# A two-layer, two-model float32 kernel on one core: ring of the transposed inputs, waits per pair of tiles, order of the first transfers

### What does this kernel compute?

```python
def first_block(x, ...):                      # mixer1(l), mixture(l)
    h = x
    for l in range(2):
        h = h + hybrid_mixer(rms_norm(h, attn_norm[l]), ...)        # norm @ w_in ... @ w_o
        h = h + hierarchical_moe(rms_norm(h, ffn_norm[l]), ...)     # 32 experts, top 2
    return rms_norm(h, final_norm)

# then two layers of a second model               # mixer2(l)
    # x @ w_in -> conv branch, two attentions, gates; three branch projections,
    # merged and projected; layer norm; feed forward of width 4096 with squared relu; layer norm
```

### Which lines change?

1. `turn_split` takes its banks from the ring v of four, without a wait between the pairs; VectorE frees each bank once `xT_lo` of the pair is written.
2. The products wait, tile by tile, for the pair that they read (`split_up_to`), and no longer for all four; the same holds for the four splits of `mT` in `mixer2`.
3. In the first `mixer1` ScalarE does `turned_hi` ahead of its first rounding of weights (`begin`), and VectorE copies the gain vectors after the two sums of squares.
4. `x` is the first transfer; positions, biases, lambda rows and router weights are sent after the first two slabs.

```diff
--- before.py
+++ after.py
@@ -426,17 +426,22 @@
 
                 pe.wait_ge(xs_ready, n_xs.up())
                 for b in range(nk // 2):
-                    bank = bank_a()
-                    if b >= 2:
-                        pe.wait_ge(xT_lo, n_lo.n + b - 1)
+                    bank = bank_v()
                     for kk in range(2):
                         for t in range(TT):
                             k = 2 * b + kk
                             last = nc.tensor.transpose(bank[:, kk * SEQ + t * P:kk * SEQ + (t + 1) * P],
                                                        src[:, t, k * P:(k + 1) * P], ident)
-                    last.then_inc(a_full, 1)
-                    turn_banks.append((na.n, bank))
-                pe.wait_ge(xT_lo, n_lo.up(nk // 2))
+                    last.then_inc(v_full, 1)
+                    turn_banks.append((nv.n, bank))
+                    split_pair[b] = n_lo.up()
+
+            split_pair = {}
+
+            def split_up_to(k):
+
+                if k // 2 in split_pair:
+                    pe.wait_ge(xT_lo, split_pair.pop(k // 2))
 
             def split_slab(kt, n, by_column):
 
@@ -479,6 +484,7 @@
                         if f == 0:
                             bank = bank_a() if ring is a_full else bank_v()
                         for k in range(kt):
+                            split_up_to(k0 + k)
                             last = mm3(bank[:, f * SEQ:(f + 1) * SEQ], both(w, ALL, k, slice(m * P, (m + 1) * P)),
                                        both(xT, ALL, k0 + k, ALL), k == 0, k == kt - 1)
                     if f == 1:
@@ -496,7 +502,7 @@
                     w = half_weights(KD // 2, 256)
                     for t in range(TT):
                         for k in range(KD // 2):
-
+                            split_up_to(i * KD // 2 + k)
                             last = mm3(bank[:, t * 256:(t + 1) * 256],
                                        both(xT, ALL, i * KD // 2 + k, slice(t * P, (t + 1) * P)), both(w, ALL, k, ALL),
                                        i == 0 and t == 0 and k == 0, i == 1 and k == KD // 2 - 1)
@@ -578,6 +584,7 @@
                     w = half_weights(KD // 2, n)
                     for t in range(TT):
                         for k in range(KD // 2):
+                            split_up_to((i % 2) * KD // 2 + k)
                             last = mm3(banks[t][:, 0:256] if i < 2 else banks[t][:, 256:TAIL],
                                        both(xT, ALL, (i % 2) * KD // 2 + k, slice(t * P, (t + 1) * P)),
                                        both(w, ALL, k, ALL), i == 0 and k == 0, i % 2 == 1 and k == KD // 2 - 1)
@@ -875,7 +882,8 @@
                 turn_split(oc, KD)
                 for i in range(4):
                     features(v_full, 4, 512, 4 * (i // 2))
-                pe.wait_ge(xT_lo, n_lo.up(4))
+                for i in range(4):
+                    split_pair[i] = n_lo.up()
                 for _ in range(4):
                     tokens()
                 turn_split(x, KD)
@@ -963,8 +971,7 @@
 
                 for b in range(nk // 2):
                     n, bank = turn_banks[n_turn.up() - 1]
-                    na.up()
-                    act.wait_ge(a_full, n)
+                    act.wait_ge(v_full, n)
                     for kk in range(2):
                         k = 2 * b + kk
                         g = gain(k)
@@ -973,7 +980,6 @@
                         else:
                             last = f(xT[0][:, k, :], two(bank)[:, kk, :], ACT.Copy, scale=g)
                     last.then_inc(xT_hi, 1)
-                    act.sem_inc(a_free, 1)
 
             def turned(nk, gain):
 
@@ -1025,8 +1031,12 @@
                 f(lam, lam, ACT.Exp).then_inc(lam_exp, 1)
 
             def mixer1(l):
-                begin(8)
-                turned_hi(KD, lambda k: vec("attn_norm", KD * l + k))
+                if l == 0:
+                    turned_hi(KD, lambda k: vec("attn_norm", KD * l + k))
+                    begin(8)
+                else:
+                    begin(8)
+                    turned_hi(KD, lambda k: vec("attn_norm", KD * l + k))
                 if l == 0:
                     sines_and_lambda()
                 slab_evac()
@@ -1258,13 +1268,12 @@
                     last = v_.tensor_scalar(xs[:, t, :], x[:, t, :], rstd[:, t:t + 1], None, ALU.mult)
                 return last
 
-            n_turn, n_hi = Tally(), Tally()
+            n_hi = Tally()
 
             def turned_lo(nk, gain):
 
                 for b in range(nk // 2):
-                    n, bank = turn_banks[n_turn.up() - 1]
-                    ve.wait_ge(a_full, n)
+                    bank = bank_v()
                     ve.wait_ge(xT_hi, n_hi.up())
                     for kk in range(2):
                         k = 2 * b + kk
@@ -1276,6 +1285,7 @@
                             v_.scalar_tensor_tensor(xT[1][:, k, :], y, g, xT[0][:, k, :].bitcast(F32), ALU.mult,
                                                     ALU.subtract)
                     ve.drain().then_inc(xT_lo, 1)
+                    ve.sem_inc(v_free, 1)
 
             def split_lo(src, k, n):
 
@@ -1414,7 +1424,9 @@
             def mixer1(l):
                 if l == 0:
                     for t in range(TT):
-                        squares(t, 0, D, xs[:, t, :])
+                        squares(t, 0, D, part(r3, 2048 + t * D, D))
+                    v_.tensor_copy(vecs, bank_v()).then_inc(v_free, 1)
+                    ve.drain().then_inc(vecs_ready, 1)
                 rms_scale(2 if l else 1)
                 normed().then_inc(xs_ready, 1)
                 turned_lo(KD, lambda k: vec("attn_norm", KD * l + k))
@@ -1818,8 +1830,6 @@
 
             ve.sem_inc(v_free, 4)
             ve.sem_inc(o_free, 2)
-            v_.tensor_copy(vecs, bank_v()).then_inc(v_free, 1)
-            ve.drain().then_inc(vecs_ready, 1)
             ve.wait_ge(x_in, 16)
             for l in range(DEPTH):
                 mixer1(l)
@@ -1848,16 +1858,19 @@
 
         @block.sync
         def _(sp):
+            sp.dma_start(x[:, :, :], io["x"][0].rearrange("(t p) d -> p t d", p=P)).then_inc(x_in, 16)
             sp.dma_start(cst[:, :], io["consts"]).then_inc(const_in, 16)
             sp.dma_start(xs[:, 0, 0:VEC_ROWS].rearrange("p (a n) -> p a n", n=P),
                          io["vectors"].rearrange("(a p) n -> p a n", p=P)).then_inc(vec_rows_in, 16)
-            sp.dma_start(x[:, :, :], io["x"][0].rearrange("(t p) d -> p t d", p=P)).then_inc(x_in, 16)
-            sp.dma_start(pos_i, io["positions"][0].partition_broadcast(P)).then_inc(small_in, 16)
-            sp.dma_start(b_f[:, :], io["b_f"].rearrange("l h -> (l h)").partition_broadcast(P)).then_inc(small_in, 16)
-            for i, n in enumerate(("lam_q1_2", "lam_k1_2", "lam_q2_2", "lam_k2_2")):
-                sp.dma_start(lam_rows[:, i, :],
-                             io[n].rearrange("l h -> (l h)").partition_broadcast(P)).then_inc(small_in, 16)
-            sp.dma_start(routew[:, :, :], io["route_w"][0].rearrange("p (k n) -> p k n", k=KD)).then_inc(routew_in, 16)
+
+            def small_inputs():
+                sp.dma_start(pos_i, io["positions"][0].partition_broadcast(P)).then_inc(small_in, 16)
+                sp.dma_start(b_f[:, :], io["b_f"].rearrange("l h -> (l h)").partition_broadcast(P)).then_inc(small_in, 16)
+                for i, n in enumerate(("lam_q1_2", "lam_k1_2", "lam_q2_2", "lam_k2_2")):
+                    sp.dma_start(lam_rows[:, i, :],
+                                 io[n].rearrange("l h -> (l h)").partition_broadcast(P)).then_inc(small_in, 16)
+                sp.dma_start(routew[:, :, :],
+                             io["route_w"][0].rearrange("p (k n) -> p k n", k=KD)).then_inc(routew_in, 16)
 
             def experts(l, c, pair):
 
@@ -1908,6 +1921,8 @@
                     continue
                 src, n = item
                 q = static.up() - 1
+                if q == 2:
+                    small_inputs()
                 if after_experts and q == after_experts["q"] + SLABS:
                     m = moe[after_experts["l"]]
                     sp.wait_ge(m["pe_done"], 1)
```

### Where does the old version spend its time?

One profiled execution on the slowest core, in us unless ns is written; L12 is line 12 of the kernel. 1 busy time (PEld: TensorE's weight loads), 2 busy tenths in 40 slices (PEclk: granted clock), 3 DMA queues, 4 the chain that ended last, 5 costly groups with the idle time before them and its releaser, 6 DMA issues.

```text
span 2003.0 us, 29372 instructions
## 1 busy us (share of the span) xinstructions
PE 1678.8 (84%) x11444; PEld 1388.0 (69%) x11444; DVE 732.0 (37%) x1557; ACT 678.7 (34%) x1147; POOL 795.7 (40%) x332
## 2 busy tenths in 40 slices
PE   5986788787987697777989888798969898779896
PEld 5876544345967543443988877797869788779885
DVE  4364311103454411003594333413338734432143
ACT  3342111112343211111436643354433465325442
POOL 3303000002403000001874547587847644548784
PEclk9968799998977799998999979899979998879998
DMA  6202499994302399995442225354524422244450
GB/s 233 95 1 110 192 421 422 422 422 187 111 0 91 162 415 422 422 422 236 169 169 106 105 85 210 111 177 166 190 104 170 147 105 106 86 178 174 163 189 22
DMA packets 55905, 386.55 MB, mean 193 GB/s; under 512 B 6256, under 2 KB 7664, under 8 KB 10480
## 3 DMA queue, kind: packets, MB, share of 16 engines
q1 hardware_dynamic: 55792, 385.01, 49.4%
HBM read 383.94 MB, written 1.05 MB: 192 GB/s over the span
## 4 chain that ended last, share of the span: by engine, by line
PE 57%; DMA 16%; DVE 11%; PEld 4%; issue 4%; DVEq 3%; ACT 3%; POOL 1%; SPq 1%; PEldq 0%; ACTq 0%
DMA r<-in_w_up 15%; PE ps_a L462 7%; PE ps_a L463 7%; PE ps_a L464 7%; PE ps_v L462 6%; PE ps_v L463 5%; PE ps_v L464 5%; PE ps_a L763 5%; PE ps_o L548 3%; DVE ps_o L1700 2%; PE ps_o L788 1%; PE ps_v L813 1%; PEld ps_v L462 1%; PEld ps_v L463 1%; PEld ps_v L464 1%
## 5 line engine op out<-in xcount | busy, mean ns | idle before, releaser
L1846 POOL TENSOR_TENSOR w_lo<-slabs,w_hi 128x1024 fp32r<-128x1024 f32 x328 | 795.5, 2433 | 1183.9 <-ACT w_hi L942 1182.5
L942 ACT CAST w_hi<-slabs 128x1024 fp32r<-128x1024 f32 x328 | 341.1, 1044 | 412.0 <-PE ps_v L464 284.9
L462 PE MATMUL ps_a<-xT_hi,w_hi 128*128 128x256 f32 (+1 forms) x1360 | 394.4, 290 | 12.2 <-DVEq L1278 6.5
L463 PE MATMUL ps_a<-xT_lo,w_hi 128*128 128x256 f32 (+1 forms) x1360 | 388.6, 286 | 0.0
L464 PE MATMUL ps_a<-xT_hi,w_lo 128*128 128x256 f32 (+1 forms) x1360 | 388.2, 285 | 0.0
L462 PEld LDWEIGHTS ps_a<-xT_hi,w_hi 128*128 128x128 f32 (+1 forms) x1360 | 264.7, 195 | 18.3 <-DVEq L1278 8.1
L462 PE MATMUL ps_v<-w_hi,xT_hi 128*128 128x256 f32 (+2 forms) x768 | 251.5, 327 | 30.6 <-DVE xT_lo L1283 22.9
L463 PEld LDWEIGHTS ps_a<-xT_lo,w_hi 128*128 128x128 f32 (+1 forms) x1360 | 264.6, 195 | 2.1 <-issue 2.0
L464 PEld LDWEIGHTS ps_a<-xT_hi,w_lo 128*128 128x128 f32 (+1 forms) x1360 | 264.5, 194 | 0.0
L463 PE MATMUL ps_v<-w_lo,xT_hi 128*128 128x256 f32 (+2 forms) x768 | 249.8, 325 | 0.0
L464 PE MATMUL ps_v<-w_hi,xT_lo 128*128 128x256 f32 (+2 forms) x768 | 249.4, 325 | 0.0
(11 more groups left out here) (257 smaller groups left out, 2407.6 us busy)
## 6 DMA issues: line engine op xcount, KB each, us to landing
slabs<-in_weights SPq DMA_DIRECT2D x162, 1024.0 KB, 4.8
slabs<-in_w_gate SPq DMA_DIRECT2D x40, 1024.0 KB, 20.0
slabs<-in_w_up SPq DMA_DIRECT2D x40, 1024.0 KB, 22.1
r<-in_w_down SPq DMA_DIRECT2D x40, 1024.0 KB, 25.4
r<-in_w_gate SPq DMA_DIRECT2D x24, 1024.0 KB, 22.9
r<-in_w_up SPq DMA_DIRECT2D x16, 1024.0 KB, 24.9
slabs<-in_w_down SPq DMA_DIRECT2D x16, 1024.0 KB, 18.1
xs<-in_w_up SPq DMA_DIRECT2D x8, 1024.0 KB, 26.0
```

The source lines that it names most:

```text
L462: mm(o, w[0], y[0], start=start, stop=False, skip_group_check=True)
L463: mm(o, w[0], y[1], start=False, stop=False, skip_group_check=True)
L942: nc.scalar.copy(w_hi[:, j % STAGES, 0:n].rearrange("p (k n) -> p k n", n=src.shape[2]), src).then_inc(hi_ready, 1)
L1846: nc.gpsimd.tensor_tensor(lo, src, hi.bitcast(F32), ALU.subtract).then_inc(lo_ready, 1)
```

### What were the times without the change?

| | us |
|---|---|
| median of 3 runs | 2006.34 (2004.54 to 2006.44) |
| the profiled execution | 2004.81 |
| its span in the trace | 2003.0 |
| TensorE busy (matmul) | 1678.8, 84% |
| GpSimd busy | 795.7, 40% |
| VectorE busy | 732.0, 37% |
| ScalarE busy | 678.7, 34% |
| mean granted TensorE clock | 0.908 of full |

### What was expected?

TensorE was taken to idle in turns, which nothing overlaps. Gains of 24 us (turns), 6 (mT splits), 3 (start) and 11 (clock) sum to 44 us, less 3 us for other limits: 1965 us, range 1951 to 1979 us.

### Did it help?

Faster: a run takes 2.3% less time than it did.

| | before | after |
|---|---|---|
| median, us | 2005.44 (4 runs, 1998.66 to 2006.44) | 1957.70 (4 runs, 1956.21 to 1958.22) |
| ratio, 95% interval | | 0.9774 (0.9756 to 0.9792) |
| profiled execution / its span, us | 2004.81 / 2003.0 | 1958.22 / 1956.4 |
| TensorE busy, us | 1678.8 | 1657.3 |
| mean granted TensorE clock | 0.908 | 0.925 |

A forecast was written before the change was run, and what follows sets the result against it.

The forecast's parts named there:

- Waits of nine turns: Turns of mixer1 and mixer2 behind the first: transposes run without a gap; three gain 3.1 us each, six 2.5 us: 24 us.
- The wait for the second pair: In mixer1, which takes two banks of one ring at once, the second pair gates the first product, at about 4.1 us.
- The clock: Products after a turn: without the two gaps the clock rises earlier, estimated at 1.2 us for each of nine turns: 11 us.
- The splits of mT: The four splits hold TensorE for 3.86 us; waiting for one gives about 2.9 us per layer: 6 us.
- The start: Program start: ScalarE turns without waiting for the first slab until 17.58 us; chain ends near 24.5, not 27.51 us: 3 us.
- The deduction of 3 us for other limits: Taken off the 44 us sum for places where weights or VectorE become the limit: 3 us.

### Why was the prediction right in sum and wrong at the start?

The forecast was 1965 us, in a range from 1951 to 1979; 1957.7 us was measured. The main cause of the gain is that TensorE hardly idles inside a turn any more (3.6 us in nine turns, where it was 27.5 us), with the clock that this brings. A turn is the sixteen transposes of one activation and what lies between them and the first product. With the turn change alone (four banks, waits pair by pair) and the old start the kernel took 1958.1 us, the time of the whole change.

- **Waits of nine turns, forecast 24 us: right cause, too small.** From first transpose to first product the nine took 61.6 us before and 30.8 us after. The forecast took the 1.97 us of eight transposes twice and came to 4.1 us for a turn; it is 3.3 us in eight of the nine, as the next matmul is issued before the last transpose has drained. The wait for the second pair that it foresaw in mixer1 shows in one of the three turns there (4.4 us, of them 0.9 us idle). Both halves are needed: four banks alone gave 5.8 us, waits per pair alone 23.5 us, both 47.9 us.
- **The clock, forecast 11 us: right in size.** It was put at 1.2 us for each turn, an estimate with no row behind it; it came to 1.3 us. The products behind the nine turns ran 35.7 us at the lower level before and 8.6 us after. A product follows the last after 0.213 us at 1.2 GHz and 0.12 us at 2.4 GHz, so 27.1 us less of it give 27.1 x (1 - 0.12 / 0.213) = 11.8 us. The kernel before, with its waits kept and only filled by useless transposes, took 1990.9 us against 2004.7 us: the clock alone is worth 11 to 18 us. One turn that no idle time precedes shows it best: before, its first eight transposes ran at the upper clock (1.03 us), TensorE waited 2.17 us, and the products ran at the lower clock for 3.4 us; after, all sixteen took 1.91 us, the one wait left was 1.35 us, and the granted clock stayed at the upper level. In another turn, behind 13.9 us of idle time in both kernels, TensorE starts low: before, idling inside the turn kept the granted clock at 0.50 through the 10 us from 1468.5 us; after, the stretch that answers to it (from 1439.3 us) showed 0.76. The Trainium skill, "TensorE: Matmul & The Clock Gate", section "What's actually happening", says that the default state is throttled and activity releases the throttle; the filled gaps bear that out.
- **The splits of mT, forecast 6 us: 3.4 us.** The wait went from 6.13 to 4.42 us in each layer. One split was taken to cost a quarter of four, but the first takes 2.05 us and the others 0.68 us each: it starts at 1196.66 us while GpSimd subtracts until 1198.16 us, and ends 0.55 us after that. This size is the term that was wrong. In the trace of the kernel after, all 28 splits of 128x512 that started while GpSimd subtracted took 2.05 to 2.48 us and ended 0.55 us behind its subtraction; the other 12 took 0.68 us. The Trainium skill, "SBUF — State Buffer", section "SBUF: two separate sides", describes a port pair that a VectorE operation with two SBUF inputs and a GpSimd operation that reads SBUF hold exclusively, so that the later one waits. The trace agrees by these 0.55 us; no run here took the subtraction away.
- **The start, forecast 3 us faster: this step failed.** It was to come from the new order: ScalarE turns before it rounds, and `x` is sent first. The first product did come at 24.2 us, as forecast, in place of 27.5 us, but luck was in it: with the turn change alone and the old start it came at 24.6 us, with the new start alone at 26.1 us. And the forecast stopped there. TensorE reads three half slabs of weights and then needs the fourth, and ScalarE rounds that one (GpSimd then makes its low part) only behind two sines that wait for VectorE's angles. Before, the fourth half was ready at 39.50 us and TensorE took it at 39.56 us, with no slack. VectorE started the angles 4.4 us earlier but ended them 0.5 us earlier, as its first three operations took 4.8 us, beside GpSimd's subtractions, and not 0.9 us.

  So TensorE reached the fourth half 0.5 us earlier only, after 3.3 us of idle time; its clock fell to 0.50 for some 9 us behind that, and the second turn began 4.3 us later than before. The turn change alone meets the same wait (2.8 us), and so does the new start alone (2.8 us).

  With the new start alone the kernel took 2009.8 us against 2004.2 us, and its trace, of a run of 2003.1 us, does not show where that went; beside the turn change the new start is worth nothing (1957.7 against 1958.1 us). With the sines moved behind two more roundings the whole change took 1951.7 us. The 4.3 us are rough: with four banks alone the second turn began at 158.3 us, 2.6 us before that of the kernel before, with a granted clock of 0.71 from 110 to 160 us where the kernel before had 0.61.
- **The deduction of 3 us for other limits** was not met as such; the limit lay in the first layer and cost more.
- **What was not forecast:** the router's 32 products of each layer, behind the turn of the mixture, ran at the lower clock throughout before and began at the upper one after: the two layers' took 14.0 us before, 10.7 us after.

From the two traces (waits, clock, splits of mT, router, first layer): 30.8 + 11.8 + 3.4 + 3.3 - 4.3 = 45.0 us, against 46.6 us between the spans. That the total came out near the forecast is partly luck: waits that gained 7 us more and a start that was worse by 7 us cancel.

### What carries over to other kernels?

A wait inside a chain of short TensorE pieces costs twice: its own time, and the clock of what follows; here the second part was a quarter to a third of the gain. Remove such waits together: of the 48 us, 24 us were missing where only the wait for a bank between the pairs was left, and 42 us where only the wait for all four pairs was. When a product is made to start earlier, follow its operands past the first one to the end of what is prefetched: in an in-order engine something unrelated (here two sines) may stand ahead of the next, and the gain turns into a wait at a worse place.

### What did the runs show of the hardware?

- Useless work can make a kernel faster: 90 more transposes of 128 x 128 in TensorE's idle time took 0.7% off, since the 1.2 GHz stretch behind the turns shrank from 35.7 to 11.4 us.
- A split of 128x512 float32 elements on VectorE took 2.05 to 2.48 us where it started in the middle of a GpSimd subtraction and ended 0.55 us behind it, 28 times of 28 in the kernel after; elsewhere it took 0.68 us. In the first layer three small operations of 128x256 on VectorE took 0.93, 2.30 and 1.54 us with GpSimd busy, and 0.29, 0.35 and 0.29 us with it idle.
- Inside a turn that began at the upper clock, waits of 2.17, 0.21 and 1.62 us between pieces of 0.85 to 1.09 us were followed by 3.4 us of products at the lower clock; with one wait of 1.35 us behind 1.91 us of transposes the clock stayed up.
